# Output stores on another queue, a reordered last norm, later loads and later turns, and zero products at the start

**Trace summary.** The page is one execution under the profiler, slowest core; times in us unless marked ns, Lnnn a source line. Parts: engine busy times, 40 slices in busy tenths (PEclk is TensorE's granted clock), DMA queues, the critical chain, the costliest instruction groups (busy, mean ns, idle before and its releaser), DMA issues.

```text
span 2951.7 us, 34802 instructions
## 1 busy us (share of the span) xinstructions
PE 2896.1 (98%) x13580; PEld 2403.7 (81%) x13580; DVE 1773.6 (60%) x2275; ACT 1486.1 (50%) x2061; POOL 81.8 (3%) x126
## 2 busy tenths in 40 slices
PE   9999999999999999999999999999899999899998
PEld 7888888888888788787888888888788888688887
DVE  5566666666655565566655555555666646566546
ACT  5456666666545564443443434434455445545544
POOL 0000000000000000000000000000000010000010
PEclk9999999999999999999999999999999999999999
DMA  7756766666766667864665655656476676576675
GB/s 235 255 180 236 235 229 224 231 227 227 254 228 234 213 230 240 291 223 135 229 201 177 200 172 197 202 164 213 142 256 209 206 222 227 170 227 216 218 219 168
DMA packets 329443, 632.07 MB, mean 214 GB/s; under 512 B 27741, under 2 KB 47005, under 8 KB 327998
## 3 DMA queue, kind: packets, MB, share of 16 engines
q1 hardware_dynamic: 269824, 508.23, 53.3%
q10 hardware_dynamic: 46702, 77.46, 8.0%
q0 software_dynamic: 12752, 44.15, 4.3%
HBM read 580.06 MB, written 49.69 MB: 213 GB/s over the span
## 4 chain that ended last, share of the span: by engine, by line
PE 92%; DVE 3%; DMA 2%; ACT 2%; issue 1%; ACTq 0%; DVEq 0%; SPq 0%
PE bank L981 28%; PE bank L983 28%; PE bank L982 28%; PE bank L614 2%; DVE w_lo L1637 1%; PE bank L835 1%; DMA raw<-in_w_gla_branch 1%; PE bank L851 1%; PE bank L708 1%; DMA raw<-in_w_in 1%; ACT w_hi L1013 1%; PE bank L843 0%; PE bank L824 0%; ACT arena L1334 0%; PE bank L682 0%
## 5 line engine op out<-in xcount | busy, mean ns | idle before, releaser
L1637 DVE TENSOR_TENSOR w_lo<-raw,w_hi 128x1024 fp32r<-128x1024 f32 (+1 forms) x980 | 1158.9, 1206 | 701.7 <-ACT w_hi L1013 689.8
L981 PE MATMUL bank<-w_lo,x_hi 128*128 128x512 f32 (+2 forms) x3888 | 1534.4, 395 | 19.7 <-DVE x_lo L1949 9.7
L983 PE MATMUL bank<-w_hi,x_lo 128*128 128x512 f32 (+2 forms) x3888 | 1513.0, 389 | 0.0
L982 PE MATMUL bank<-w_hi,x_hi 128*128 128x512 f32 (+2 forms) x3888 | 1511.9, 389 | 0.0
L1013 ACT ACTIVATE w_hi<-raw 128x1024 fp32r<-128x1024 f32 (+1 forms) x980 | 993.9, 1044 | 699.8 <-PE bank L983 253.4
L981 PEld LDWEIGHTS bank<-w_lo,x_hi 128*128 128x128 f32 x3888 | 733.2, 189 | 173.5 <-DVE x_lo L1949 11.9
L983 PEld LDWEIGHTS bank<-w_hi,x_lo 128*128 128x128 f32 x3888 | 732.9, 188 | 151.7
L982 PEld LDWEIGHTS bank<-w_hi,x_hi 128*128 128x128 f32 x3888 | 733.6, 189 | 147.2 <-issue 2.9
L1018 ACT ACTIVATE x_hi<-bank 128x512 fp32r<-128x512 f32 (+1 forms) x104 | 57.2, 588 | 291.9 <-PE bank L614 291.9
L1642 DVE TENSOR_TENSOR x_lo<-bank,x_hi 128x512 fp32r<-128x512 f32 (+1 forms) x104 | 67.0, 676 | 165.5 <-ACT x_hi L1018 165.5
L2293 POOL DMA_DIRECT2D proj<-stage x60 | 43.0, 717 | 2586.8 <-DVE stage L2168 1652.6
(11 more groups left out here) (219 smaller groups left out, 1282.7 us busy)
## 6 DMA issues: line engine op xcount, KB each, us to landing
raw<-in_w_in SPq DMA_DIRECT2D x496, 512.0 KB, 5.0
raw<-in_w_up SPq DMA_DIRECT2D x128, 512.0 KB, 4.0
raw<-in_w_down SPq DMA_DIRECT2D x128, 512.0 KB, 4.5
raw<-in_w_out SPq DMA_DIRECT2D x96, 512.0 KB, 4.8
raw<-in_w_ssd_branch SPq DMA_DIRECT2D x64, 512.0 KB, 5.6
proj<-stage POOLq DMA_DIRECT2D x60, 512.0 KB, 5.6
arena<-proj ACTq DMA_DIRECT2D x50, 512.0 KB, 4.8
raw<-in_w_gla_branch SPq DMA_DIRECT2D x32, 512.0 KB, 5.5
```

The lines of the kernel that those rows point to most:

```text
L981: pe.matmul(o, x_hi[:, xk, tokens(t)], w_lo[:, r, k, 0:b.n], start=a, stop=False)
L982: pe.matmul(o, x_hi[:, xk, tokens(t)], w_hi[:, r, k, 0:b.n], start=False, stop=False)
L983: op = pe.matmul(o, x_lo[:, xk, tokens(t)], w_hi[:, r, k, 0:b.n], start=False, stop=z_)
L1637: TT(w_lo[:, p % SPLIT_RING, 0:b.per, 0:b.n], raw[:, p % RAW_RING, 0:b.per, 0:b.n], w_hi[:, p % SPLIT_RING, 0:b.per, 0:b.n].bitcast(F32), ...
```

**Timings so far.**

| what | value |
|---|---|
| time, median of 3 runs | 2962.7 us (2957.05 to 2965.86) |
| profiled execution: its time, its span | 2953.14 us, 2951.7 us |
| busy: TensorE, VectorE, ScalarE, GpSimd | 2896.1, 1773.6, 1486.1, 81.8 us |
| granted TensorE clock, whole span; first 50 us | 0.993; 0.93 |
| 1200 to 1250 us: TensorE busy, DMA moved | 45.61 us, 281 GB/s |
| 950 to 1000 us: TensorE busy, DMA moved | 46.49 us, 250 GB/s |
| weight loads on the chain between 1170 and 1255 us | 9.45, 10.08 and 9.67 us |
| all weight loads, median from issue to landing | 4.7 us |
| loads of `ln_g`, `ln_b`: size, median to landing | 1 MB each, 6.4 and 9.9 us |
| the eight zero products at the start (L630) | 3.40 us from 1.05 us |

**Task.**

```python
def first_block(x, ...):              # x is 1 x 256 x 2048, float32
    mix = hybrid_mixer(x, ...)        # one projection, SSD and gated linear attention, gated sum, w_out
    x = layer_norm(ALPHA * x + mix, ln1_g[l], ln1_b[l])
    x = layer_norm(ALPHA * x + squared_relu_mlp(x, w_up[l], w_down[l]), ln2_g[l], ln2_b[l])
    return x

def hybrid_mixer(h, ...):
    proj = h @ w_in
    ...
    branch_ssd = y @ w_ssd_branch     # y: 64 heads of the SSD, normalized by group
    branch_gla = o @ w_gla_branch
    merged = (sigmoid(gate_ssd + gate_bias[0]) * branch_ssd
              + sigmoid(gate_gla + gate_bias[1]) * branch_gla)
    return merged @ w_out

def second_block(x, ...):             # two layers of attention of three kinds
    for l in range(2):
        h = _rms_norm(x, norm_pre[l])
        ...
        x = x + _rms_norm(concat([o_a, o_b, o_c]) @ w_out[l], norm_post[l])
    return x
```

**Patch.** Four things are changed. The result is stored by SyncE after all weight loads, in an order of its own, and VectorE has a sequence of its own for the last edge. The input rows that the first norm's sum starts from are loaded in four column blocks instead of two token halves, one step later, and the norm's weights are loaded in a stage of their own, in the output projection (first norm) and the MLP (second norm). The lower SSD heads are turned from step 5 on instead of step 2. At the start, 14 more products of zeros follow the first turned input, and the first weight piece is split after the first two input chunks instead of before them.

```diff
...
 SSD_FIRST, SSD_PACE = 54, 26
 GLA_PACE = 26
+LOWER_FIRST = 5
 SSD_IN = 2 * D
 CONV_W = 4
 CONV_T = 6
-WARM = 8
+WARM, WARM_ON = 8, 14
 GLA_H, GLA_K, GLA_V, GLA_C, GLA_R = 4, 256, 512, 64, 16
 FF = 4 * D
...
 CHUNKS = ((0, 0), (1, 0), (0, 1), (1, 1), (2, 0), (2, 1), (3, 0), (3, 1))
 HALVED = 4
+RESULT = (0, 1, 4, 6, 2, 3, 5, 7)
 HT_RING = 3
 SSD_STEP = {"load": 0, "u": 3, "dec": 6, "bt": 8, "z": 10, "x": 12, "y": 16, "off": 19, "out": 23}
...
     for j in range(NB):
         b = block(weight_at(i["w_out"][0], j * BLK, BLK), KT, KT, BLK, "sum", ("mix",), j, True)
+        if j == 0:
+            beside(b, "norm_weights", 0, at=2)
     edge_of(0, [b])
...
                 edge_into(0, b)
                 beside(b, "sum_begins", 1, at=12)
+                beside(b, "norm_weights", 1, at=16)
         for j in range(NB):
             b = block(weight_at(w_down[f * D:(f + 1) * D], j * BLK, BLK), KT, KT, BLK, "sum", ("down", f), j, True)
...
         def at_start():
+            def zeros(n):
+                for _ in range(n):
+                    pe.matmul(bank[7][:, 0:P], drained[:, 1, 0, 0:P], drained[:, 1, 0, 0:P], start=True, stop=True)
+
             pe.wait_ge(*start.dve["zeros"])
-            for _ in range(WARM):
-                pe.matmul(bank[7][:, 0:P], drained[:, 1, 0, 0:P], drained[:, 1, 0, 0:P], start=True, stop=True)
+            zeros(WARM)
             turn_input(0)
+            zeros(WARM_ON)
             yield
...
             for n in range(4):
                 for t in range(NT):
-                    yield 2 + 3 * n + t
+                    yield LOWER_FIRST + 3 * n + t
                     m = 2 * n + t
                     pe.wait_ge(*half_in[n % 2][n])
...
             act.dma_start(ident[:, :], i["identity"]).then_inc(*ident_in())
             for k in range(8):
-                if k % 2 == 0:
+                if k >= 2 and k % 2 == 0:
                     convert(k // 2)
                 act.wait_ge(*start.pe["turned", k])
                 high(4 + k % 4, 4 * (k // 2), k % 2).then_inc(*start.act("hi", k))
+                if k == 1:
+                    convert(0)
             yield
...
             for n in range(4):
                 for t in range(NT):
-                    yield 2 + 3 * n + t
+                    yield LOWER_FIRST + 3 * n + t
                     m = 2 * n + t
                     act.wait_ge(*turned.pe["turned", m])
...
                 yield
                 act.wait_ge(*merge.pe["o_turned", 7])
-                for t in range(NT):
-                    act.dma_start(total[:, t, :], rows(i["x"][0])[:, t, :]).then_inc(*load[1]("total"))
+                for c in range(NB):
                     yield
-                    yield
-                rows_of = ("ln1_g", "ln1_b")
+                    cols = slice(c * BLK, (c + 1) * BLK)
+                    act.dma_start(total[:, :, cols], rows(i["x"][0])[:, :, cols]).then_inc(*total_in("total"))
+                yield
+                yield
+                act.wait_ge(*total_in["total"])
             else:
                 act.wait_ge(*edge.pe["turned", 0, 7])
                 act.wait_ge(*edge.dve["y", 0, 7])
                 act.wait_ge(*edge.dve["lo", 0, 7])
-                rows_of = ("ln2_g", "ln2_b")
-            act.dma_start(ln_g, row_of(i[rows_of[0]][0], D)).then_inc(*load[1]("ln", n))
-            yield
-            yield
-            if n == 0:
-                act.wait_ge(*drain_dve[start_of["ssd_branch", NB - 1].number])
-            act.dma_start(ln_b, row_of(i[rows_of[1]][0], D)).then_inc(*load[1]("ln", n))
-            yield
-            yield
-            act.wait_ge(*load[1]["ln", n])
             for t in range(NT):
                 yield
                 A(total[:, t, :], total[:, t, :], ACT.Copy, scale=ALPHA).then_inc(*total_up.act("scaled", n, t))
+
+        def norm_weights(n):
+            if n == 0:
+                act.wait_ge(*merge.pe["o_turned", 7])
+                act.wait_ge(*drain_dve[start_of["ssd_branch", NB - 1].number])
+            else:
+                act.wait_ge(*edge.dve["y", 0, 7])
+            for to, name in ((ln_g, ("ln1_g", "ln2_g")[n]), (ln_b, ("ln1_b", "ln2_b")[n])):
+                act.dma_start(to, row_of(i[name][0], D)).then_inc(*load[1]("ln", n))
+                yield
+                yield
         def edge_stage(n):
...
             one_over_root(1)
             if n == 3:
-                for m, (c, t) in enumerate(CHUNKS):
-                    act.wait_ge(*edge.dve["y", n, m])
-                    cols = slice(c * BLK, (c + 1) * BLK)
-                    act.dma_start(rows(out[0])[:, t, cols], total[:, t, cols]).then_inc(*out_done(n - 1, m))
                 return
             take(1)
...
             dve.memset(drained[:, 1, 0, 0:P], 0.0).then_inc(*start.dve("zeros"))
             for k in range(8):
-                if k % 2 == 0:
+                if k >= 2 and k % 2 == 0:
                     convert(k // 2)
                 dve.wait_ge(*start.act["hi", k])
                 lower(4 + k % 4, 4 * (k // 2), k % 2).then_inc(*start.dve("lo", k))
+                if k == 1:
+                    convert(0)
             yield
...
             for n in range(4):
                 for t in range(NT):
-                    yield 2 + 3 * n + t
+                    yield LOWER_FIRST + 3 * n + t
                     m = 2 * n + t
                     dve.wait_ge(*turned.act["hi", m])
...
                 some = total[:, t, cols]
                 if n < 2:
+                    dve.wait_ge(*load[1]["ln", n])
                     STT(some, some, mean_var[:, t, 0:1], ln_g[:, cols], ALU.subtract, ALU.mult).then_inc(
                         *edge.dve("centred", n, m))
...
                     op = STT(some, some, root[:, t, :], xr[:, t, cols], ALU.mult, ALU.add)
                 op.then_inc(*edge.dve("y", n, m))
+
+            def last_chunks():
+
+                l = n - 2
+
+                def taken(b, t):
+                    j = b.info[1]
+                    dve.wait_ge(*(summed[b.last] if t else tail[b.number]))
+                    dve.wait_ge(*drain_dve.now)
+                    some = total[:, t, j * BLK:(j + 1) * BLK]
+                    TT(some, bank[2 * b.half + t][:, :], some, ALU.add).then_inc(*edge.dve("sum", n, j, t))
+
+                def mean(t):
+                    dve.wait_ge(*post.act["square", l, NB - 1, t])
+                    dve.tensor_reduce(root[:, t, :], sq2[:, t, :], AX, ALU.add).then_inc(*edge.dve("squares", n, t))
+                    dve.wait_ge(*edge.dve.now)
+                    root_of(edge, (n, t), root[:, t, :], root[:, t, :], D, 1e-6)
+
+                third, fourth = ends
+                taken(third, 0)
+                taken(fourth, 0)
+                times_gain(l, NB - 2, (0,))
+                mean(0)
+                times_gain(l, NB - 1, (0,))
+                taken(third, 1)
+                dve.wait_ge(*post.dve.now)
+                dve.wait_ge(*edge.act["root", n, 0])
+                chunk(0)
+                times_gain(l, NB - 2, (1,))
+                chunk(1)
+                chunk(4)
+                taken(fourth, 1)
+                chunk(6)
+                mean(1)
+                times_gain(l, NB - 1, (1,))
+                dve.wait_ge(*post.dve.now)
+                dve.wait_ge(*edge.act["root", n, 1])
+                for m in (2, 3, 5, 7):
+                    chunk(m)
             def low(m):
...
             if n >= 2:
                 times_gain(n - 2, NB - 3)
+            if n == 3:
+                last_chunks()
+                return
             sums(0)
             chunk(0)
             chunk(1)
-            if n == 3:
-                chunk(4)
-                chunk(6)
-                sums(1)
-                for m in (2, 3, 5, 7):
-                    chunk(m)
-                return
             low(0)
             sums(1)
...
                 sp.dma_start(raw[:, slot, 0:b.per, col:col + width], part).then_inc(*landed[slot](p))
                 col += width
+        for m in RESULT:
+            c, t = CHUNKS[m]
+            cols = slice(c * BLK, (c + 1) * BLK)
+            sp.wait_ge(*edge.dve["y", 1 + LAYERS, m])
+            sp.dma_start(rows(out[0])[:, t, cols], total[:, t, cols]).then_inc(*result_out(m))
+        sp.wait_ge(*result_out.now)
     sync()
     tensor()

...
```

More of the change, by code:

```diff
@@ L440, in emit @@
     gate_in = tally("gate_in", 16)
+    total_in = tally("total_in", 16)
     columns_in = tally("columns_in", 16)
@@ L449, in emit @@
     out_done = tally("out_done", 16)
+    result_out = tally("result_out", 16)
     start = stage("start")
@@ L904, in tensor @@
         stages = {"start": at_start, "shared": ssd_shared, "ssd": ssd_group, "lower": turned_lower,
-                  "gla_begin": nothing, "gla": gla_head, "heads_o": turn_heads_o, "sum_begins": nothing,
+                  "gla_begin": nothing, "gla": gla_head, "heads_o": turn_heads_o, "sum_begins": nothing, "norm_weights": nothing,
```

(4 more changed lines are left out.)

**After the run.** About level: a run takes 0.42% less time than it did.

The changed kernel takes 2944.95 us (median of 6 runs, 2943.56 to 2953.61) against 2958.7 us (median of 6, 2954.44 to 2965.86) for the kernel before: ratio 0.9958, 95% interval 0.994 to 0.9976. The ratio is that of the means. It stands for 12.4 us of 2958.7, with 7.1 to 17.8 us inside the interval; the medians differ by 13.8 us. The forecast counted from 2962.7 us, the median of three runs of the kernel before. Six runs gave 2958.7 us, so 4.0 us of the 9.4 us between forecast and result lie in that starting point.

A forecast was written before the change was run, and what follows sets the result against it. TensorE, busy for 2896.1 of 2951.7 us, was taken to bound the kernel. Terms of 2.8, about 3, about 1 and 1.6 us sum to 8.4 us, giving 2954.3 us, range 2948 to 2960.

The forecast's parts named there:

- the four places: Where the forecast saw gains: turning of the lower heads, branch stage, kernel start and kernel end; 8.4 us in all.
- The end: Last stores and sums: four stores go out early on SyncE, about 1.3 us, plus reordered sums 0.3 us; 1.6 us.
- The branch stage: Turning the merged output waits 4.4 us for VectorE behind slow weight loads; moved norm weights and smaller rows win about 3 us.
- The start: First ten weight matmuls run at low clock; fourteen more zero products raise it earlier but end near 11 us; about 1 us.
- the order of the sums: Kernel end: one addition and one square leave the path, but VectorE gets behind before them; 0.3 us.
- The lower heads: Turning them later removes the 2.1 us fetch wait; 1.4 us between turned halves may stay; 2.1 to 3.5, say 2.8 us.
- The way to a slower kernel: ScalarE, waiting for rows or loading norm weights, holds up weight conversion; ends near 2966 us; chance of slower 0.06.

**Why the prediction was wrong, and what the runs showed.**

The direction was forecast, and the four places were the right ones. The sum was 8.4 us where 12.4 us were measured, because three terms were too small and one too large. Besides, the forecast counted from 2962.7 us, where six runs put the kernel before at 2958.7 us.

**Main cause.** TensorE waited less ahead of the first norm, and its clock did not fall there. Up to the first edge (the norm behind the output projection, where every kernel has a wait of about 3.05 us) its waits fell from 13.3 to 4.3 us and its time at half clock from 10.2 to 0 us, and the changed kernel was 9.6 us ahead at that point. Of the 9.0 us of waits 3.3 us are only filled with new zero products, and 2.8 us of the low clock lay inside a wait. What is left, 5.7 us of waits and half of the other 7.4 us of low clock, makes 9.4 us. The largest single part was the norm's loads, above all the moved norm weights: put alone into the kernel before, the new loads of weights and input rows brought the first edge 5.0 us forward (1377.5 to 1372.5 us), and put back alone in the changed kernel, the old loads set it back by 4.1 us. With the rows alone put back it came 1.3 us later. The end of the kernel gave another 2.4 us.

**The branch stage: forecast about 3 us, measured about 5.** The place and the larger of two waits were forecast rightly. In the kernel before the 2 MB of norm weights are issued right behind the gate loads of a block (start, duration of the issue):

```profile
1215.93 0.45 ACTq L1300 DMA_DIRECT2D arena<-in_ln_g  x1
1216.77 0.37 ACTq L1305 DMA_DIRECT2D arena<-in_ln_b  x1
```

The four weight loads issued next took 9.2 to 9.8 us, VectorE stood behind them, and TensorE waited 2.5 us for the merged output, the gated sum of the two branches. With the norm's loads alone changed, those four loads took 4.8 to 5.7 us and this wait was gone (one of 0.8 us came 22 us later); with the old loads alone put back they took 9.5 to 10.0 us and the wait was 2.5 us again. The other wait of the kernel before, 1.9 us, began 5 us ahead of the norm weights. It went too, but with the old loads put back it was only 0.4 us, so its cause stays open.

The prediction put all these loads in the same queues, but SyncE issues the weights and ScalarE the others. The Trainium skill, "DMA: Bandwidth & Descriptors", section "Issuing engines are not separate DMA queues", says that transfers of different issuing engines share the same 16 DMA engines and interleave; this case's trace agrees, as SyncE's weights were slowed by ScalarE's loads (9.2 to 9.8 us against 4.8 to 5.7). The step that failed is that only waits were counted. Behind the old waits TensorE also ran 3.4 us at half clock, which costs 1.7 us of work. The two rows of the granted clock from 1190 to 1260 us (busy us and count of TensorE, its weight loads, VectorE, ScalarE and GpSimd, then clock, DMA share and GB/s), before and then changed:

```profile
1190.00:1260.00 70.00, 65.61 (x289) 53.52 (x288) 41.23 (x45) 34.49 (x37) 0.00 (x0) 0.98 0.83 285
```

```profile
1190.00:1260.00 70.00, 69.17 (x317) 57.10 (x317) 41.11 (x47) 33.78 (x37) 0.00 (x0) 1.00 0.76 261
```

The Trainium skill, "TensorE: Matmul & The Clock Gate", section "Terms", counts the cost of the low clock as the time spent there times the share of pulses not passed. This case agrees in the main: of eight profiled variants of this kernel, three that had no low clock in the MLP, from the wait at the norm ahead of it to the wait at the norm behind it, took 724.4 to 724.6 us there, and four that had 3.4 us of it 726.5 to 727.4 us, of which 1.7 us is that cost and the rest longer waits. The kernel before had 6.8 us of it, 1.0 us of that inside a wait, and took 727.2 us.

**The start: forecast about 1 us, measured 2.5 to 2.6 in the changed kernel's profile.** The step that failed was to cost the fourteen new zero products at 0.43 us each, so that they would end near 11 us, behind the operands. They took 3.29 us together, 0.235 us each, and the first weight product followed at 9.4 us at full rate. The prediction took the clock for not yet risen. In fact it had risen by 3.9 us in the kernel before, where TensorE had run nothing but the first zero products, and it fell again while TensorE waited 3.76 us for its first operands. Nine weight products, not ten, then ran at the low rate. The rows of 4 to 7 and 7 to 14 us show it, before and then changed:

```profile
4.00:7.00 3.00, 1.52 (x12) 1.12 (x11) 0.00 (x0) 0.44 (x1) 0.00 (x0) 1.00 1.03 362
7.00:14.00 7.00, 3.88 (x9) 3.10 (x10) 3.65 (x4) 2.64 (x4) 0.00 (x0) 0.52 1.04 384
```

```profile
7.00:14.00 7.00, 7.00 (x47) 6.28 (x46) 3.86 (x5) 3.21 (x6) 0.00 (x0) 1.00 1.04 385
```

So the new products did not raise the clock, they kept it. With the zero products and the order of the first splits put back alone, the wait (3.24 us) and the low clock came back, and the 21st weight piece was split 2.5 us later. The changed kernel's profile is a favourable one: over eight profiles TensorE's 100th weight product began at 40.7 to 41.6 us with the new start and at 42.9 to 43.6 us with the old, 2.2 us apart in the mean.

**The end: forecast 1.6 us, measured 2.4.** That ScalarE's run of issues held the stores back was right: with the stores alone put back on ScalarE, the time behind TensorE's last product grew from 8.5 to 10.0 us. The other part, the order of the sums, was put at 0.3 us and is 0.65 by the traces: VectorE needs 6.2 us behind the last product in all six profiles with the new order and 6.85 us in both with the old. It was not run by itself.

**The lower heads: forecast 2.8 us, measured about 1.5.** The fetch wait of 2.1 us went, as forecast. The waits between turned halves, which were to stay at 1.4 us or go, grew to 2.0 us. With the lower heads alone put back to step 2, the fetch wait was 2.4 us, with 3.4 us of low clock behind it, and the first edge came 3.3 us later.

These four, 5.0 and 2.6 and 2.4 and 1.5, make 11.5 us; the measured 12.4 us lies 0.9 us above, well inside its interval of 7.1 to 17.8 us. The parts do not simply add: put back one at a time, the start, the norm's loads and the lower heads set the first edge back by 4.6, 4.1 and 3.3 us, 12.0 us in all, where the whole change brought it 9.6 us forward. The way to a slower kernel that was named, ScalarE held up by its wait for the rows or by the norm weights beside the output projection, did not happen: between its wait of 0.8 us in the branch stage and the first edge the changed kernel waits 0.5 us in all.

The whole time does not separate the parts. With one part put back the ratio to the kernel before was 0.9954 to 0.9964 against 0.9958 with all four, each with an interval of about 0.0011 to 0.0016 to either side, so the sizes above come from stretches of single traces. These are uncertain by about 1 us: with the stores alone put back, the program is the same up to the first edge, yet it came 1.0 us later. The start and the lower heads were not run alone on the kernel before, and the second norm's weights, moved with the first's, were not run apart.

**What to carry to other kernels.**

Cost a wait of the bounding engine with what the clock does behind it: here a wait of 2 to 4 us was often followed by 3.4 us at half rate, 1.7 us more. Before idle time is filled with dummy work, read the granted clock on both sides of it, since keeping a clock and raising one are priced differently. Loads that are not needed for a hundred microseconds, as the norm weights here, should not be issued together with loads that feed the next block, whichever engine issues them.

**What the runs showed of the hardware.**

Products of zeros count for the clock. In the kernel before the first eight took 0.43 us each (3.40 us in all), and the granted clock was 1.00 from 3.9 us on, before TensorE ran anything else. In the changed kernel fourteen more took 0.235 us each and the clock stayed at 1.00, where without them it fell. When it first rose differed, from 3.9 to 7.2 us over eight profiles. The Trainium skill, "TensorE: Matmul & The Clock Gate", section "What's actually happening", says that the throttled state is the default and that activity releases it; these rows agree.

The same wait does not always bring the clock down. Behind the wait of 3.05 us at the first edge, profiled in eight variants of the kernel, the clock was at half for 6.8 us in the kernel before, for 3.4 us in three kernels and not at all in three more; in one it fell about 30 us later, behind another wait, of 2.2 us. The spread of the times goes with the mean clock, though not run by run: of the runs of the kernel before, one with a mean clock of 0.990 took 2966.61 us and one with 0.995 took 2956.16 us, and of the changed kernel's, 0.992 went with 2953.61 us and 0.996 with 2943.56 us. The stretch of the first attention layer, from the wait at the norm behind the MLP to the wait at the norm behind that layer, holds no changed code; it took 430.5 us in one profile and 432.5 to 437.1 us in seven, so a pair of single profiles can mislead by 6 us.
